# A decoder layer on one core: the last projection loaded in the dense stage, other slots for the expert weights, an earlier root, and the last block by row tile

## The chip, the cores and the metric

One core of a Trainium2 chip runs the whole layer. The metric is the device time of one execution in microseconds; the kernel is timed as a whole, with its transfers. TensorE multiplies, VectorE and ScalarE work element by element, GpSimd has two small operations here, and SyncE issues every transfer.

## The reference

The layer takes 256 tokens of width 2048 through two token mixers in parallel (HGRN2, a gated linear recurrence, and MoBA, block attention), a mixture of 32 experts, and a per-layer embedding gate (PLE). All is float32.

```python
h = rmsnorm(x, norm_mix_g)
proj = h @ w_in                       # 2048 x 11264
...                                   # o_hgrn, o_moba from the parts of proj
merged = sigmoid(gate_a) * (o_hgrn @ w_up_hgrn) + sigmoid(gate_b) * (o_moba @ w_up_moba)
x = x + merged @ w_out
x = x + hier_moe(rmsnorm(x, norm_ffn_g), ...)   # top group, top 2 of its 8 experts, per token
hp = rmsnorm(x, norm_ple_g)
x = x + sigmoid(hp @ w_ple_gate) * (p @ w_ple_proj)
return rmsnorm(x, norm_final_g)
```

An expert is `(silu(x @ w_gate) * (x @ w_up)) @ w_down` with three weights of 4 MB each. The "last projection" of the title is `p @ w_ple_proj`: p is 256 x 256, the weight 256 x 2048 (2 MB). It needs nothing of the layer.

## The kernel before

**Dense stage** (bites 0 to 239). The weights of the input, up and output projections come from HBM as halves of 2 MB into a ring of three buffers (line 295; a half waits until the one three before it is used up). A half holds four bites of 128 x 1024. For each bite ScalarE writes the high part (`hi`, line 431, a copy to fp32r) and VectorE the remainder (`lo_dense`, line 757); TensorE then makes three products, high x high, low x high and high x low (lines 1261 to 1263), for two halves of the inner dimension and two row tiles of 128 tokens: 12 products a bite. A block is 512 output columns, 8 bites long (4 in the up projections). Its two sums stand in two PSUM banks (`acc`), so that the next block starts only when the last one has been evacuated. The first block also has the turning of x on its path: `turned_hi` and `turned_lo` write the high and low parts of the normalised input and take the first eight bites between (lines 448 to 457 and 744 to 752). The mean square of x, for the RMS factor, is taken by ScalarE at bites 8 and 9 (`squares`, line 398), and its root at bite 10 (`root`, line 422), ahead of the first evacuation (`evacuate`, line 474), which applies the factor.

**Routing gap.** After the last dense bite the router's logits are made, VectorE picks group and experts in a chain of small operations (lines 975 to 1011), TensorE counts the tokens of each expert with seven small products (lines 1419 to 1425), and VectorE makes the first selection of rows.

**Expert passes.** A pass serves one window of up to 32 tokens of one expert; here there are 32 passes. In a pass TensorE multiplies with the gate slab (`half_hidden`, line 1449), adds the rows of the pass before into place (`combine`, line 1477; VectorE adds them to y, line 1113), multiplies with the up slab (1449 again), gathers the tokens of the next pass (`dispatch`, line 1434), folds partial sums (1456), turns the window (1442) and multiplies with the down slab (line 1508). Passes 0 and 1 are written out, the others run in a loop on every engine. The slabs lie in fixed slots: in the loop gate in `slot_e` (half of the arena), up in `slot_b` (ring buffer 2 and the bites' high parts), down in `slot_a` (ring buffers 0 and 1). SyncE issues the next gate slab when this pass's gate products are done (line 302), and up and down in the same manner (lines 305, 308), always in the order gate, up, down. Between pass 1 and pass 2 the last projection is made: SyncE loads its weight and p into `hT_all` (lines 343, 344) after the up products of pass 1, ahead of pass 2's up and down slabs; TensorE makes eight results of 512 columns (`project`, line 1517), ScalarE copies them out (line 646).

**PLE stage.** 32 bites again, four blocks of 8, both row tiles side by side in each bite. `gate` work of a block: ScalarE's sigmoid (line 696), three VectorE operations for each row tile (lines 1165, 1167, 1172), ScalarE's partial squares (line 414). After the last block come root, reciprocal, the final scaling of row tile 0 by VectorE (line 1177) and of row tile 1 by ScalarE (line 704), and two stores of 1 MB (line 373).

The lines that the rest speaks of:

```python
pe.wait_ge(s["rows_act"], m * 2 + 2)   # combine, v == 0: both of ScalarE's row copies
AT_SQUARES = (8, 9)                   # the bites at which x is squared
ple_ring = [hT_all[:, 0:4096], hT_all[:, 4096:8192], arena[:, 4096:8192]]
```

## Time and profile before

| | |
|---|---|
| median of 3 runs | 1796.99 us (1796.84 to 1797.42) |
| the profiled execution | 1796.21 us, span of its trace 1794.4 us |
| TensorE busy | 1630.7 us, 91% of the span |
| VectorE, ScalarE busy | 790.4 us (44%), 522.8 us (29%) |
| moved by DMA | 556.92 MB, mean 310 GB/s |
| mean granted clock of TensorE | 0.953 |

The times in rows are microseconds from the start of the span, unless marked ns. PE is TensorE, PEld its weight loads, DVE VectorE, ACT ScalarE, SP SyncE. In a matmul row "out<-in" names the tiles; DMA share is the busy share of the core's 16 DMA engines. The granted clock is a share of 2.4 GHz. Matmuls overlap, so a row's duration of one is longer than the distance between two.

### The profile page before, as it was taken

The page shows a single profiled execution, that of the slowest core. Times are in us where ns is not written, and L with a number is a line of the kernel's source. Part 1 is how long each engine was busy: PE and PEld are TensorE (multiplying, and loading weights), DVE is VectorE, ACT ScalarE, POOL GpSimd, SP SyncE. Part 2 cuts the span into 40 slices and gives each one's busy share as a digit, 9 for nine tenths or more (in the row PEclk, how much of TensorE's full clock was granted, in tenths as well). Part 3 has the DMA queues.
Part 4 walks back from the last instruction along what each step waited for, and adds up shares of the span by engine and source line. Part 5 has one row for each costly group of instructions (what it writes and reads, how often), then busy time and mean ns, then how long its engine had stood idle before and what let it go on. Part 6 is the DMA issues. An engine that isn't in the chain of part 4 may idle for free.

```text
span 1794.4 us, 21452 instructions
## 1 busy us (share of the span) xinstructions
PE 1630.7 (91%) x8810; PEld 992.4 (55%) x8810; DVE 790.4 (44%) x1130; ACT 522.8 (29%) x747; POOL 7.6 (0%) x6
## 2 busy tenths in 40 slices
PE   7999999999999999899897889888888888887997
PEld 6888888888888888633332333232323333333585
DVE  4456666555554665442332323233333323232564
ACT  6543334445544444321111111111111010111364
POOL 0000000000010000000000000000000000000000
PEclk9999999999999999899998989898899889998999
DMA  8453444454455566589999999999999999999751
GB/s 313 178 187 141 150 179 166 163 188 165 164 222 201 188 252 271 234 342 377 432 432 432 432 432 431 432 432 432 431 432 432 432 431 432 432 430 432 316 200 49
DMA packets 26910, 556.92 MB, mean 310 GB/s; under 512 B 3056, under 2 KB 3184, under 8 KB 5232
## 3 DMA queue, kind: packets, MB, share of 16 engines
q1 hardware_dynamic: 26864, 556.25, 75.0%
q8 instruction: 35, 0.57, 0.1%
q14 instruction: 11, 0.09, 0.0%
HBM read 554.14 MB, written 2.10 MB: 310 GB/s over the span
## 4 chain that ended last, share of the span: by engine, by line
PE 57%; DMA 38%; ACT 2%; DVE 1%; issue 1%; SPq 0%; DVEq 0%; ACTq 0%
DMA arena<-in_w_gate 37%; PE acc L1261 12%; PE acc L1263 12%; PE acc L1262 12%; PE acc L1449 9%; PE big L1261 2%; PE big L1263 2%; PE big L1309 2%; PE big L1262 2%; PE big L1477 1%; PE big L1508 1%; DMA ring<-in_halves 1%; PE big L1517 1%; PE mid L1434 1%; ACT bite_hi L431 1%
## 5 line engine op out<-in xcount | busy, mean ns | idle before, releaser
L757 DVE TENSOR_TENSOR bite_lo<-ring,bite_hi 128x1024 fp32r<-128x1024 f32 x240 | 295.0, 1245 | 220.9 <-ACT bite_hi L431 220.2
L431 ACT ACTIVATE bite_hi<-ring 128x1024 fp32r<-128x1024 f32 x240 | 253.5, 1060 | 297.0 <-PE acc L1263 288.6
L1261 PE MATMUL acc<-bite_hi,hT_hi 128*128 128x512 f32 x832 | 328.9, 395 | 6.8 <-ACT work L474 3.3
L1263 PE MATMUL acc<-bite_lo,hT_hi 128*128 128x512 f32 x832 | 324.7, 390 | 0.0
L1262 PE MATMUL acc<-bite_hi,hT_lo 128*128 128x512 f32 x832 | 324.6, 390 | 0.0
L1113 DVE TENSOR_TENSOR y_all<-y_all,big 128x512 f32<-128x512 f32 x248 | 170.4, 688 | 263.0 <-PE big L1477 263.0
L1449 PE MATMUL acc<-arena,small 128*32 128x512 f32 x1024 | 150.8, 744 | 107.4 <-DMA arena<-in_w_gate 104.8
L1477 PE MATMUL big<-work,small 128*128 128x512 f32 x512 | 228.6, 599 | 1.2 <-ACT work L631 1.2
L1261 PEld LDWEIGHTS acc<-bite_hi,hT_hi 128*128 128x128 f32 x832 | 156.9, 189 | 41.5 <-DVE bite_lo L757 9.6
L1263 PEld LDWEIGHTS acc<-bite_lo,hT_hi 128*128 128x128 f32 x832 | 156.6, 188 | 33.0
L1262 PEld LDWEIGHTS acc<-bite_hi,hT_lo 128*128 128x128 f32 x832 | 156.9, 189 | 31.2
L1477 PEld LDWEIGHTS big<-work,small 128*128 128x128 f32 x512 | 94.5, 190 | 134.7 <-issue 132.6
L1508 PE MATMUL big<-slot_a,small 128*32 128x512 f32 x992 | 143.3, 730 | 19.6 <-DVE small L1099 10.8
L1449 PEld LDWEIGHTS acc<-arena,small 128*32 128x32 f32 x1024 | 36.4, 132 | 220.5 <-DMA arena<-in_w_gate 130.2
L1449 PE MATMUL acc<-slot_b,small 128*32 128x512 f32 x992 | 112.9, 595 | 0.0
L1105 DVE COPY work<-big 128x512 f32<-128x512 f32 x64 | 41.2, 686 | 158.6 <-PE big L1508 158.6
L614 ACT ACTIVATE small<-acc 128x512 f32<-128x512 f32 x32 | 19.1, 598 | 313.9 <-PE acc L1449 313.9
L631 ACT ACTIVATE work<-big 128x512 f32<-128x512 f32 x64 | 34.7, 595 | 199.0 <-PE big L1508 199.0
L1508 PEld LDWEIGHTS big<-slot_a,small 128*32 128x32 f32 x992 | 36.5, 129 | 101.7 <-issue 101.7
L609 ACT ACTIVATE small<-acc 128x512 f32<-128x512 f32 x32 | 19.1, 597 | 225.9 <-PE acc L1449 225.9
L1449 PEld LDWEIGHTS acc<-slot_b,small 128*32 128x32 f32 x992 | 29.4, 109 | 78.8 <-issue 78.0
L1434 PE MATMUL mid<-xtok,small 128*32 128x512 f32 x528 | 65.0, 611 | 1.6 <-DVE small L1025 1.6
(253 smaller groups left out, 1383.9 us busy)
## 6 DMA issues: line engine op xcount, KB each, us to landing
arena<-in_w_gate SPq DMA_DIRECT2D x31, 4096.0 KB, 23.6
slot_a<-in_w_down SPq DMA_DIRECT2D x31, 4096.0 KB, 23.6
slot_b<-in_w_up SPq DMA_DIRECT2D x30, 4096.0 KB, 22.8
ring<-in_halves SPq DMA_DIRECT2D x59, 2048.0 KB, 7.8
hT_all<-in_halves SPq DMA_DIRECT2D x6, 2048.0 KB, 8.5
arena<-in_w_up SPq DMA_DIRECT2D x1, 4096.0 KB, 18.5
slot_b<-in_w_gate SPq DMA_DIRECT2D x1, 4096.0 KB, 12.3
hT_all<-in_w_up SPq DMA_DIRECT2D x1, 4096.0 KB, 21.7
```

Source lines behind the costliest of these rows:

```text
L431: nc.scalar.activation(bite_hi[:, BITE * buf:BITE * (buf + 1)], src, ACT.Copy).then_inc(hi_ready, 1)
L757: tt(bite_lo[:, at], ring[g // PER_HALF % RING][:, quarter:quarter + BITE], bite_hi[:, at].bitcast(F32), ALU.subtract).then_inc(lo_ready, 1)
L1105: nc.vector.tensor_copy(y_sb[:, 512 * k:512 * (k + 1)], big[:, 512 * k:512 * (k + 1)])\
L1113: tt(ys, x_t[v % 2][:, w] if first else ys, big[:, 512 * (v % 4):512 * (v % 4 + 1)], ALU.add)\
L1261: mm(dst, x_hi, y_hi, start=start, stop=False)
L1262: mm(dst, x_lo, y_hi, start=False, stop=False)
L1263: return mm(dst, x_hi, y_lo, start=False, stop=stop)
L1309: ins = mm(big[:, P * m:P * (m + 1)], k_h[:, h, P * b:P * (b + 1)], q_h[:, h, P * b:P * (b + 1)], start=True, stop=True)
L1434: ins = mm(mid[WIN * q:WIN * (q + 1), 512:1024], sel[:, t, :], x_t[t][:, 512 * q:512 * (q + 1)], start=t == 0, stop=t == 1)
L1449: ins = mm(bank[rows, :], win[:, k, :], w[:, FE * k:FE * (k + 1)], start=k < TILES, stop=k >= DC - TILES)
L1477: mm(big[:, 512 * (v % 4):512 * (v % 4 + 1)], sel_T[:, t, :], y_sb[:, 512 * n:512 * (n + 1)], start=True, stop=True).then_inc(s["filled"], 1)
L1508: ins = mm(big[rows, 512 * n:512 * (n + 1)], hid[:, c, :], w_d[:, D * c + 512 * n:D * c + 512 * (n + 1)], start=True, stop=True)
```

## The change

What it does:

- The weight of the last projection is loaded in the dense stage, behind the first half of the output projection, into a buffer of its own (`proj_all`, in the place of `y_all`), and p after it, over the masks and the rotary tables; y lies in ring buffer 0. The constants come in three transfers instead of two.
- Results 0 and 1 of the projection are made in the routing gap, results 2 to 7 before pass 16, between two loops (`PROJECT_AT`). The counting products wait as before, but five of them release the next step and two have a semaphore and a bank of their own.
- In the loop down slabs go to `slot_c` (`hT_all`), up and gate slabs as before. Pass 2's up slab waits for pass 1's gate products, its down slab for pass 1's up products.
- `combine` waits for one row copy at a time.
- x is squared at bites 5 and 6, inside block 0; the root stands at the end of `turned_hi`, and a dummy operation brings the Silu table behind it.
- The last PLE block is done for row tile 0 first and then for row tile 1, with all its eight bites kept; each row tile has its own mean, root, scaling and store. Row tile 1 is scaled in two parts (1280 columns by VectorE, 768 by ScalarE) and stored in two.

```diff
+PROJECT_AT = EXPERTS // 2
+ROWS_FROM = 2
+LAST = N_PLE * IN_BITES - BUFS
-AT_SQUARES = (8, 9)
+AT_SQUARES = (5, 6)
+BY_DVE = 1280
-        ple_ring = [hT_all[:, 0:4096], hT_all[:, 4096:8192], arena[:, 4096:8192]]
-        times_g = ring[0][:, :]
+        ple_ring = [arena[:, 0:4096], arena[:, 4096:8192], ring[1][:, :]]
+        times_g = hT_all[:, 0:HALF]
...
+        def ple_bite(b):
+
+            if b < LAST:
+                at = slice(BITE * ((DENSE + b) % BUFS), BITE * ((DENSE + b) % BUFS + 1))
+                return bite_hi[:, at], ple_lo[:, at]
+            at = slice(BITE * (b - LAST), BITE * (b - LAST + 1))
+            return bite_lo[:, at], last_lo[:, at]
...
@@ SyncE @@
+                if h == FIRST_OUT // PER_HALF:
+
+                    sp.dma_start(proj_sb, ple_proj).then_inc(s["proj_in"], 16)
+                    sp.wait_ge(s["mx_ready"], 2)
+                    sp.dma_start(p_T, pt).then_inc(s["proj_in"], 16)
...
             load_gate(2, slot_e, e_in)
+            sp.wait_ge(gate_done, 2)
+            load_up(2, slot_b, b_in)
             sp.wait_ge(up_done, 2)
-            sp.dma_start(proj_sb, ple_proj).then_inc(s["proj_in"], 16)
-            sp.dma_start(p_T, pt).then_inc(s["proj_in"], 16)
-            load_up(2, slot_b, b_in)
-            load_down(2, slot_a, a_in)
+            load_down(2, slot_c, c_in)
...
-            for t in range(TT):
-                sp.wait_ge(s[("fin_dve", "fin_act")[t]], 1)
-                sp.dma_start(ov[t], times_g[:, t * D:(t + 1) * D]).then_inc(s["stored"], 16)
+            sp.wait_ge(s["fin_dve"], 1)
+            sp.dma_start(ov[0], times_g[:, 0:D]).then_inc(s["stored"], 16)
+            sp.wait_ge(s["fin_dve"], 2)
+            sp.dma_start(ov[1][:, 0:BY_DVE], times_g[:, D:D + BY_DVE]).then_inc(s["stored"], 16)
+            sp.wait_ge(s["fin_act"], 1)
+            sp.dma_start(ov[1][:, BY_DVE:D], times_g[:, D + BY_DVE:2 * D]).then_inc(s["stored"], 16)
@@ ScalarE @@
+                    if n == 0 and j % 2 and j // 2 in AT_SQUARES:
+                        squares(AT_SQUARES.index(j // 2))
...
             turned_hi(0, learnt("g_mix"))
+            root(0)
+            nc.scalar.activation(stat[:, 145:146], stat[:, 144:145], ACT.Silu)
...
-                if g in AT_SQUARES:
-                    squares(AT_SQUARES.index(g))
-                if g == AT_SQUARES[1] + 1:
-                    root(0)
+                if g == IN_BITES - 1 + LAG:
                     act.wait_ge(s["r0_ready"], 1)
...
+            projected_out(0)
+            projected_out(1)
...
-            with act.Fori(2, passes) as m:
+            with act.Fori(2, PROJECT_AT) as m:
+                expert(m)
+            for v in range(2, 8):
+                projected_out(v)
+            with act.Fori(PROJECT_AT, passes) as m:
                 expert(m)
...
-            root_table()
-            part_of_x4(N_PLE - 1)
-            root(3)
+            for t in range(TT):
+                gate(2 * N_PLE - 2 + t)
+                root_table()
+                act.wait_ge(s["p_out"], 2 * N_PLE - 1 + t)
+                part_squares(2, 2 * N_PLE - 2 + t)
+                last_root(t)
+                if t == 0:
+                    nc.scalar.activation(stat[:, 147:148], stat[:, 144:145], ACT.Sigmoid)
@@ VectorE @@
             turned_lo(0, learnt("g_mix"))
-            dve.wait_ge(consts_in, 16)
+            mean_squares(0)
+            factors(0)
+            dve.wait_ge(consts_in, 32)
...
@@ TensorE @@
+            pe.wait_ge(s["proj_in"], 32)
+            project(0)
+            project(1)
...
-                    pe.wait_ge(s["rows_act"], m * 2 + 2)
-                if v == 2:
-                    pe.wait_ge(s["rows_dve"], m * 2 + 2)
+                if v < 2:
+                    pe.wait_ge(s["rows_act"], m * 2 + (ROWS_FROM + v + 1))
+                elif v < 4:
+                    pe.wait_ge(s["rows_dve"], m * 2 + (ROWS_FROM + v - 1))
...
+            with pe.Fori(2, PROJECT_AT) as m:
+                expert(m, steady, (m * 16, m * 16, m * 16))
+            pe.wait_ge(s["rows_act"], 2 * PROJECT_AT + ROWS_FROM)
+            pe.wait_ge(s["rows_dve"], 2 * PROJECT_AT + ROWS_FROM)
+            for v in range(2, 8):
+                project(v)
             pe.wait_ge(s["proj_out"], 8)
+            with pe.Fori(PROJECT_AT, passes) as m:
+                expert(m, steady, (m * 16, m * 16, m * 16))
...
+            for b in range((N_PLE - 1) * IN_BITES):
...
+            for t in range(TT):
+                for b in range((N_PLE - 1) * IN_BITES, N_PLE * IN_BITES):
+                    if t == 0:
+                        pe.wait_ge(lo_ready, DENSE + b + 1)
+                    ple_products(b, t)
```

## Rows read from the trace of the kernel before

**Rows 1.** The page: shares of the chain by line; one group of instructions.

```profile
DMA arena<-in_w_gate 37%; PE acc L1261 12%; PE acc L1263 12%; PE acc L1262 12%; PE acc L1449 9%; PE big L1261 2%; PE big L1263 2%; PE big L1309 2%; PE big L1262 2%; PE big L1477 1%; PE big L1508 1%; DMA ring<-in_halves 1%; PE big L1517 1%; PE mid L1434 1%; ACT bite_hi L431 1%
...
L631 ACT ACTIVATE work<-big 128x512 f32<-128x512 f32 x64 | 34.7, 595 | 199.0 <-PE big L1508 199.0
```

**Rows 2.** The chain of waits in time: start us, us, what.

```profile
50.40 0.23 PE acc L1262
...
784.27 7.06 PE big L1477 x16
...
795.27 1.85 PE mid L1434 x16
...
804.98 13.99 PE big L1517 x32
...
819.60 1.18 issue
...
847.41 20.54 DMA arena<-in_w_gate
```

**Rows 3.** Windows: us, busy by engine (instructions), granted clock, DMA share, GB/s.

```profile
769.10:795.00 25.90, 25.40 (x183) 9.98 (x176) 11.80 (x27) 5.05 (x10) 0.00 (x0) 1.00 0.78 325
795.00:824.60 29.60, 25.85 (x135) 11.05 (x135) 3.71 (x10) 7.70 (x15) 0.00 (x0) 1.00 0.88 364
868.00:1655.00 787.00, 666.35 (x4050) 245.69 (x4050) 249.53 (x490) 92.56 (x189) 0.00 (x0) 0.91 1.00 432
```

**Rows 4.** DMA issues: count, KB each, median us from issue to landing.

```profile
arena<-in_w_gate SPq DMA_DIRECT2D x31, 4096.0 KB, 23.6
...
hT_all<-in_w_up SPq DMA_DIRECT2D x1, 4096.0 KB, 21.7
```

**Rows 5.** Timeline of SyncE at the first passes: start us, us, the transfer issued.

```profile
747.41 1.58 SPq L305 DMA_DIRECT2D hT_all<-in_w_up  x1
768.81 0.33 SPq L308 DMA_DIRECT2D arena<-in_w_down  x1
...
794.97 0.33 SPq L343 DMA_DIRECT2D hT_all<-in_ple_proj  x1
...
824.63 0.35 SPq L302 DMA_DIRECT2D arena<-in_w_gate  x1
```

**Rows 6.** Windows of the routing gap.

```profile
750.30:754.70 4.40, 0.02 (x1) 0.00 (x0) 3.76 (x19) 1.14 (x2) 0.00 (x0) 0.74 0.90 387
754.70:763.00 8.30, 6.68 (x30) 3.66 (x30) 3.23 (x16) 1.04 (x6) 0.00 (x0) 0.52 1.01 434
```

**Rows 7.** Timeline of TensorE in the loop; in brackets idle time before.

```profile
1101.36 3.64 PE L1449 MATMUL acc<-arena,small 128*32 128x512 f32 x32 [2.75 <-DMA arena<-in_w_gate]
```

**Rows 8.** Timeline of all engines at the end of block 0.

```profile
38.65 1.27 ACT L474 ACTIVATE work<-acc,stat 128x512 f32<-128x512 f32 x2
...
39.48 0.77 PE L1261 MATMUL acc<-bite_hi,hT_hi 128*128 128x512 f32 x1 [2.77 <-ACT work L474]
```

**Rows 9.** Timeline of all engines in pass 0, at the folds.

```profile
774.34 1.08 PE L1456 MATMUL mid<-cst,small 128*128 128x32 f32 x8
...
775.09 1.28 ACT L619 ACT_TABLE_LOAD   x1
```

**Rows 10.** Timelines of VectorE, ScalarE and SyncE in the last block.

```profile
1763.73 2.35 DVE L764 TENSOR_TENSOR ple_lo<-hT_all,bite_hi 128x1024 fp32r<-128x1024 f32 x2
...
1781.87 0.69 ACT L696 ACTIVATE ring<-big,stat 128x512 f32<-128x512 f32 x1 [0.67 <-PE big L1263]
1782.57 1.28 ACT L403 ACT_TABLE_LOAD   x1
...
1784.74 0.63 ACT L414 ACTIVATE ring<-y_all 128x512 f32<-128x512 f32 x1
...
1786.33 2.00 ACT L704 ACTIVATE ring<-ring,stat 128x2048 f32<-128x2048 f32 x1 [0.23 <-DVE stat L731]
...
1787.64 1.05 SPq L373 DMA_DIRECT2D out<-ring  x2
```

211 lines of the change are left out of this document (112 added, 99 removed).

## The prediction

> **What bounds the kernel now.** I read the chain of waits first: 37% of the span hangs on one kind of transfer, the experts' gate weights; nearly all the rest is TensorE at the split-precision products (lines 1261 to 1263) [rows 1]. In order of time the chain shows three stages: TensorE at the dense products to about 747 us, a start-up of the expert passes to 868, and then, from pass 4 to pass 31, gate loads with a few matmuls between them, of which the first stands for the 28 [rows 2]. The windows settle what kind of wait that is: from 868 to 1655 the DMA engines are busy all the time at 432 GB/s [rows 3]. A pass reads three slabs of 4096 KB, 12.58 MB, which at 432 GB/s is 29.1 us, 9.71 us a slab. So TensorE's work in that loop is free, bytes are not, and the start-up costs whatever the stream is not moving there. From 769 to 795 it ran at 325 GB/s and from 795 to 824.6 at 364 [rows 3]. The SyncE issues say why. Pass 1's gate and up weights are landed at 769.1 (747.41 + 21.7) [rows 4, 5]; the next load is issued at 768.81, a bare moment before; pass 2's gate slab follows when pass 0's up matmuls are through, and then nothing until 794.97, when the PLE projection (2 MB, and 0.26 MB of p with it) goes ahead of two expert slabs; and pass 3's gate slab is issued at 824.63 only, since TensorE sits 14 us in that projection first [rows 2, 5]. The end, after 1781.8, is a tail of small operations and a store.
>
> **The change, part by part.** The sum is made against the profiled execution: span 1794.4, its own time 1796.2; the median of the runs is 0.8 higher.
>
> *The weight stream (the big term).* The projection's 2.36 MB move to the dense stage, there costing TensorE nothing if the ring keeps ahead: the load goes behind the first half of the output projection. A half is 4 bites and a bite is 12 products of 0.227 us each in the chain [rows 2], 2.72 us, so 10.9 us of matmuls per half against 4.9 us of transfer; 5.5 us more once is absorbed. The wait for the second max (mx_ready) ahead of p's load is long satisfied, so nothing queues behind it on SyncE. Pass 2's up slab is now issued when pass 1's gate matmuls end (before: its up matmuls, and behind the projection), its down slab no longer after the projection. The stream then has always something queued: up(2) is issued by 784.3 (pass 1's combine follows its gate matmuls there [rows 2]), while gate(2) ends at 769.1 + 2 x 9.71 = 788.5; down(2) by 795.0, where the projection was issued, against up(2)'s end at 798.2. The next test is gate(3), which needs gate(2)'s matmuls. These start at 820.8 before (819.60 + 1.18) and at 806.2 at the latest without the 14.6 us from 804.98 to 819.60 [rows 2]; gate(3) is thus issued by 824.6 - 14.6 = 810.0, less what the routing gap gives (3.4, below), 806.6, against 807.9 when down(2) ends. An idle queue needs 769.1 - 19.4 - 747.0 = 2.6 us ahead. So 0.7 us may be lost here and at up(3); from gate(4) on the lead only grows. Gate(4) lands at 769.1 + 8 x 9.71 = 846.8 instead of 847.41 + 20.54 = 867.95 [rows 2]: 21.1 us, less 0.7: **-20.4**. All passes after it are bound by the stream in both kernels, so the whole of it arrives at the last gate slab, and the PLE stage follows from there. Bounds: -16 (no gain in the gap, and a lead missed at each of three loads) to -21.5.
>
> *The routing gap.* Before, TensorE idles 4.4 us there and then runs 14 counting and 16 dispatch instructions at a mean granted clock near 0.5, 6.7 us busy [rows 6], where a dispatch at the full clock takes 1.85 us [rows 2]. Now two projections (1.75 us each, 13.99 / 8) fill 3.5 of the 4.4 us, end before the one-hots are there, and leave the clock at its upper level; four of the 14 instructions no longer stand before the wait. So the 6.7 us become half, 3.4 us less for TensorE: used above as lead and worth nothing more, since the stream is the bound. If the clock stays low, only the four instructions (0.9) are gained. ScalarE's two copies (0.6 each) end about when the exponentials are asked for.
> The row shows the clock near 0.5, its 1.2 GHz level, right after idling. The Trainium skill ("TensorE: Matmul & The Clock Gate", Part 1) has the array throttled by default and released by activity; by that rule the projections keep the counts at 2.4 GHz, and if they did not count as activity, pass 0 would start 2.5 us later and the time be 0.5 to 2 us longer. The trace has the 14 us of projections followed by matmuls at the full clock.
>
> *The pause in mid-loop.* Before pass 16 TensorE waits for the rows (two copies of 0.6 to 0.7, 1.4), does six projections (10.5), waits for the last copy and restarts (0.6 + 1.2): 13.7 us. It idles 2.75 us before a gate slab anyway [rows 7], so pass 16 begins 11 us late. A gate load is issued 23.6 us before it lands [rows 4], of which 9.7 + 2.6 it needs itself: 11.3 us cover. Just hidden; each pass regains at least 2.75. I take **+0.3**; with the cover gone every microsecond beyond it is paid once, bounds 0 and +6.
>
> *The slots, y in the ring, the finer rows waits.* Nothing in the loop, where TensorE waits for DMA. After the last pass the first combine waits for one of two row copies of 0.6 us [rows 1]: **-0.5**.
>
> *The root in block 0.* ScalarE is busy without a break from the second half's landing to the first evacuation at 38.65, for which TensorE waits 2.77 us [rows 8]. Squares, square-root table and Silu table all stood in that stretch and still do; only the order changes. Added: a dummy of 0.2, and the wait for the mean, which now stands right behind the last bite of block 0: VectorE must subtract that bite first (1.2) and scale. If the root's table load runs while its operation waits, that wait is covered. It does so at 775.09, where a table loads although the folds it waits for are written only to about 775.4 [rows 9]. So +0.45, and one more constants transfer ahead of the second half, +0.15: **+0.6**; bounds -0.5 and +3 (wait uncovered, and more products at 1.2 GHz).
>
> *The last PLE block by row tile.* Row tile 0 alone takes 1.36 us a bite, but VectorE makes bites at 1.2 us and starts the fourth only at 1763.73, when six gating operations are through [rows 10]. TensorE reached the block at 1760.0 (E = 1781.83, just before the gating of tile 1 at 1781.87, less 8 x 2.72), wants the fourth bite at 1764.1 and gets it at 1764.9: +0.85. Bites 28 to 31 wait for no buffer and keep ahead. After the last matmul (E) before: the table load at E + 0.74, squares of tile 1 at E + 2.9, final scaling at E + 4.5, 2.0 long, stores from E + 5.8, end at E + 12.6 [rows 10]. Now tile 0 is scaled and stored under tile 1's matmuls. Gating needs no turn behind tile 0's, so squares start at the table's end, E + 2.2, scaling at E + 3.8, and takes 0.9 for its 1280 and 768 columns. Then one MB is stored, not two: 6.76 us from the first issue to the end less 1.05 MB at 432 GB/s, 4.3, from E + 4.7. The end is E + 9.0, a gain of 3.6; with the 0.85, **-2.7**; bounds -3.6 and -0.5 (three more waits of VectorE, or the two parts' stores one after the other).
> The table load is 1.28 us and its user starts 0.02 later [rows 10]. The Trainium skill ("ScalarE: Activation LUTs", What ACT_TABLE_LOAD costs) puts a drain of about 1.38 us beside it; by that the squares would start at E + 3.6 and the time be 1.4 us longer. The trace disagrees at this very load.
>
> **Sum.** -20.4 + 0.3 - 0.5 + 0.6 - 2.7 = -22.7: span 1771.7, time 1773.5, and beside the median **1774.3**.
>
> **Rivals.**
> 1. *The start-up passes stay late.* TensorE does not gain in the gap, and gate(3), up(3) and down(3) each miss their turn: -16 in place of -20.4, **1778.7**. For it: the lead is 1.3 us where 2.6 are needed. Against: each slab is slack by itself after gate(4).
> 2. *The mid-loop pause starves the stream*: 13.7 us less 2.75 leaves 11 against 11.3. If up or down slabs have 3 to 5 us less cover than the gate's, +3 to +6, **1778.5**. Against: TensorE would be warm after the projections, where it is often at the lower clock.
> 3. *Slower than before.* The down slabs go into hT_all now, next to the arena's gate slabs. Should the stream run below 432 GB/s there, each of 28 passes pays. It decides from 22.7 us over 816 us, 2.8%, 420 GB/s; at 408 a pass is 30.8 us, +48, **1822**. Against: the up slab of pass 1 went into hT_all at the full rate (two slabs in 21.7 us) [rows 4].
> 4. *The change does not fill the stream*: the loads are bound to come late and only the 2.36 MB (5.5 us), the tail and the small terms count: 1797.0 - 5.5 - 2.7 + 0.1, **1788.9**.
>
> **How the numbers follow.** Forecast 0.66, rivals 0.13, 0.15, 0.03, 0.03. The forecast's own range, from the root and tail bounds, is 1771 to 1777.5; with rivals 1 and 2, 1770.5 to 1781.5. Less than 0.2% either way (3.6 us) is what a measurement of this kernel can't tell from no change; faster 0.96, same 0.01, slower 0.03.
>
> **What would show it.** Right: 430 GB/s or more from 770 on; pass 4's gate slab lands near 847; one issue of the projection near the output stage, none after; a granted clock of 1.00 in the counts; a gap before pass 16 without a dip of DMA; the first store over before the last matmul ends; 9 us from there to the end. Wrong: a stretch under 400 GB/s after pass 2 (rival 1), a dip near 1200 (2), slabs over 9.8 us all through the loop (3), or TensorE idle for over 3.5 us before block 1.

## The result, and the profile after

The changed kernel runs in 1774.36 us (median of 4 runs, 1769.99 to 1775.78), the kernel before in 1796.91 us (4 runs, 1793.9 to 1797.42): a ratio of 0.9877, 95% interval 0.986 to 0.9894. It is faster by 1.2%. The forecast was 1774.3. The profiled execution took 1773.86 us, its span is 1772.0, against 1794.4: 22.4 us less.

The page of the kernel after, its header and the head of the chain; the second line answers to the first of [rows 1]:

```profile
span 1772.0 us, 21497 instructions
...
DMA arena<-in_w_gate 34%; PE acc L1318 12%; PE acc L1320 12%; PE acc L1319 12%; PE acc L1518 10%; PE big L1547 2%; PE big L1578 2%; PE big L1366 2%; PE big L1318 2%; PE big L1319 2%; PE big L1320 2%; DMA hT_all<-in_w_down 1%; DMA ring<-in_halves 1%; PE mid L1503 1%; PE big L1477 1%
```

The line of the projections (now L1477) still has its 1%: they are still done, but no load waits for them at the start. The chain in order of time (start us, us, what), to be read against [rows 2]:

```profile
827.93 21.64 DMA arena<-in_w_gate
...
1168.28 21.34 DMA hT_all<-in_w_down
1194.88 10.55 PE big L1477 x24
```

Pass 4's gate slab lands at 827.93 + 21.64 = 849.57, where it landed at 867.95. The windows of the same stretches as in [rows 3] (us, busy by engine, granted clock, DMA share, GB/s):

```profile
769.10:795.00 25.90, 25.40 (x180) 9.90 (x172) 10.33 (x24) 5.58 (x10) 0.00 (x0) 1.00 0.99 424
795.00:824.60 29.60, 28.57 (x214) 12.70 (x214) 10.42 (x21) 4.55 (x10) 0.00 (x0) 1.00 1.00 422
868.00:1636.00 768.00, 654.13 (x3960) 241.91 (x3959) 242.21 (x477) 93.51 (x190) 0.00 (x0) 0.92 1.00 432
```

325 GB/s became 424 and 364 became 422, and from 868 on the stream runs at 432 as before. SyncE's own timeline shows why, as in [rows 5]:

```profile
619.19 0.43 SPq L336 DMA_DIRECT2D proj_all<-in_ple_proj  x1
...
766.80 0.33 SPq L325 DMA_DIRECT2D arena<-in_w_down  x1
...
792.95 0.33 SPq L325 DMA_DIRECT2D hT_all<-in_w_down  x1
805.11 0.35 SPq L319 DMA_DIRECT2D arena<-in_w_gate  x1
```

and the DMA issues' view, asked for two of these alone, the load at 766.80 and the one at 805.11, gives the time to landing in its last column, as in [rows 4]:

```profile
arena<-in_w_down SPq DMA_DIRECT2D x1, 4096.0 KB, 13.2
...
arena<-in_w_gate SPq DMA_DIRECT2D x1, 4096.0 KB, 14.6
```

The projection is loaded at 619, under dense matmuls. Pass 2's down slab is asked for at 792.95 with no projection in front of it, and pass 3's gate slab at 805.11 instead of 824.63. Pass 1's down slab (issued at 766.80) landed at 780.0 and pass 3's gate slab at 819.7. The forecast had named 430 GB/s or more from 770 on as a sign of being right; that sign was missed by a little (424 and 422).

**Where the 22.4 us came from**, each term from the two traces:

| stretch | before | after | measured | forecast |
|---|---|---|---|---|
| start to the issue of pass 1's gate load | 747.04 | 747.22 | +0.2 | +0.6 |
| from there to pass 4's gate slab landed | 120.9 | 102.35 | -18.6 | -20.4 |
| pass 4's to pass 31's gate slab | 787.2 | 787.0 | -0.2 | +0.3 |
| pass 31's gate slab to the first PLE product | 37.6 | 36.2 | -1.4 | -0.5 |
| first PLE product to the last (E) | 89.1 | 90.3 | +1.2 | +0.85 |
| E to the end | 12.6 | 9.0 | -3.6 | -3.6 |

The forecast for the span was -22.7, so it was met to 0.3 us, but not by six right terms: the stream brought 1.8 less than forecast and the small terms brought some 1.5 more between them.

### The profile page after: what moved, and what is told of

Same layout as the page of the kernel before. It is cut to its first block, busy times and chain, and to the rows that moved or that the text cites. A ratio compares the mean times of both kernels' runs of the same rounds, so it can differ in the third digit from the quotient of the medians.

```text
span 1772.0 us, 21497 instructions
## 1 busy us (share of the span) xinstructions
PE 1624.3 (92%) x8810; PEld 990.2 (56%) x8810; DVE 791.8 (45%) x1136; ACT 524.3 (30%) x753; POOL 7.6 (0%) x6
## 4 chain that ended last, share of the span: by engine, by line
PE 60%; DMA 36%; ACT 2%; DVE 1%; issue 1%; SPq 0%; DVEq 0%; ACTq 0%
DMA arena<-in_w_gate 34%; PE acc L1318 12%; PE acc L1320 12%; PE acc L1319 12%; PE acc L1518 10%; PE big L1547 2%; PE big L1578 2%; PE big L1366 2%; PE big L1318 2%; PE big L1319 2%; PE big L1320 2%; DMA hT_all<-in_w_down 1%; DMA ring<-in_halves 1%; PE mid L1503 1%; PE big L1477 1%
## 5 line engine op out<-in xcount | busy, mean ns | idle before, releaser
L1161 DVE TENSOR_TENSOR ring<-ring,big 128x512 f32<-128x512 f32 x248 | 170.4, 687 | 250.9 <-PE big L1547 250.9
L1578 PE MATMUL big<-hT_all,small 128*32 128x512 f32 x960 | 134.5, 711 | 18.6 <-DVE small L1147 11.4
L667 ACT ACTIVATE work<-big 128x512 f32<-128x512 f32 x64 | 34.7, 594 | 193.4 <-PE big L1578 193.4
L1578 PEld LDWEIGHTS big<-hT_all,small 128*32 128x32 f32 x960 | 34.3, 126 | 94.9 <-issue 94.9
## 6 DMA issues: line engine op xcount, KB each, us to landing
arena<-in_w_gate SPq DMA_DIRECT2D x31, 4096.0 KB, 23.6
slot_b<-in_w_up SPq DMA_DIRECT2D x30, 4096.0 KB, 22.8
slot_b<-in_w_gate SPq DMA_DIRECT2D x1, 4096.0 KB, 12.2
```

Source lines behind the costliest of these rows:

```text
L1161: tt(ys, x_t[v % 2][:, w] if first else ys, big[:, 512 * (v % 4):512 * (v % 4 + 1)], ALU.add)\
L1578: ins = mm(big[rows, 512 * n:512 * (n + 1)], hid[:, c, :], w_d[:, D * c + 512 * n:D * c + 512 * (n + 1)], start=True, stop=True)
```

## The experiments

Each is an edit of the changed kernel, run on the chip: the first eight once each, the last four in four or five executions. The changed kernel's own executions reach from 1769.99 to 1777.9 us, so a single total says little about 2 or 3 us, and the traces are compared stretch by stretch. Two words are used from here on. The *lead* of a load is how long before the end of the load ahead of it SyncE issues it; the *distance* is the time between their landings. With work queued the distance is 9.7 us, as 4.19 MB at 432 GB/s asks for. Both come from SyncE's timeline and the landing times of the DMA view. The *start-up* is the stretch from the issue of pass 1's gate load to the landing of pass 4's gate slab.

### The two causes in the stream, one at a time

First the projection's loads go back behind pass 1's up matmuls, with the slabs of pass 2 behind them, while all eight projections are done in mid-loop:

```
-                if h == FIRST_OUT // PER_HALF:
-                    sp.dma_start(proj_sb, ple_proj).then_inc(s["proj_in"], 16)
...
-            sp.wait_ge(gate_done, 2)
+            sp.wait_ge(up_done, 2)
+            sp.dma_start(proj_sb, ple_proj).then_inc(s["proj_in"], 16)
+            sp.dma_start(p_T, pt).then_inc(s["proj_in"], 16)
             load_up(2, slot_b, b_in)
-            sp.wait_ge(up_done, 2)
             load_down(2, slot_c, c_in)
```

> The changed kernel with the loads of the last projection (2.36 MB) back between pass 2's gate and up slabs and pass 2's up slab waiting for pass 1's up products again; all eight projections are made before pass 16, none in the routing gap. So TensorE's pause stays out of the start-up, the bytes and the order of the loads are as before. My theory (two causes that do not add): pass 4's gate slab lands near 861.7 us (up(2) at 813.1, four slabs after it at 9.7 and one late issue), 12 later than in the changed kernel (849.6), and 6 earlier than in the kernel before (867.95); time 1786 to 1789. Rival (the pause of TensorE is the whole loss, the bytes hide in it): 851 or earlier. Rival (only the bytes count): 849.6 + 5.5 = 855.

1788.62 us, beside 1794.6 for the kernel before on the same chip. Pass 4's gate slab, issued at 841.01, lands 22.8 us later at 863.8. The other half of the change: the loads stay early, the eight projections go back between pass 1 and pass 2.

```
-PROJECT_AT = EXPERTS // 2
+PROJECT_AT = 2
...
-            project(0)
-            project(1)
...
-            for v in range(2, 8):
+            for v in range(8):
                 project(v)
```

> The changed kernel with all eight projections between pass 1 and pass 2, as before the change; the loads stay as in the changed kernel (projection loaded in the dense stage, up(2) and down(2) early), and the routing gap is idle. My theory: gate(3) can't be issued until pass 2's gate products are done, about 824 us, so the stream stands still from 809 to 826 and pass 4's gate slab lands at 867 to 868, as in the kernel before: the early loads alone buy nothing, time 1791 to 1794. Rival (the gain is the bytes and the order): it lands near 855 to 858, time 1780 to 1783.

1793.22 us; pass 4's gate slab lands at 870.5. SyncE's timelines of the two, first of the kernel with the loads put back:

```profile
796.28 0.33 SPq L360 DMA_DIRECT2D proj_all<-in_ple_proj  x1
...
797.12 0.43 SPq L322 DMA_DIRECT2D slot_b<-in_w_up  x1
797.60 1.06 SPq L325 DMA_DIRECT2D hT_all<-in_w_down  x1
808.43 0.35 SPq L319 DMA_DIRECT2D arena<-in_w_gate  x1
```

and of the kernel with the projections put back:

```profile
785.65 0.33 SPq L322 DMA_DIRECT2D slot_b<-in_w_up  x1
796.29 0.33 SPq L325 DMA_DIRECT2D hT_all<-in_w_down  x1
825.53 0.35 SPq L319 DMA_DIRECT2D arena<-in_w_gate  x1
```

With the loads back, the queue runs dry ahead of 796.28 and then has 2.36 MB and two slabs at once; pass 3's gate load follows with a lead of 16.6 us. With the projections back, pass 2's loads are in time and pass 3's gate load isn't (lead -12.2, distance 24.4).

Both kernels have the change's other parts, so the start-up is compared by itself: 120.9 us before the change, 116.7 with the loads put back, 124.8 with the projections put back, 102.4 with neither. Pass 4's gate slab came 2 us or more later than the two expectations said (863.8 for 861.7, 870.5 for 868). The early loads alone buy nothing. (Of the 3.9 us that this kernel is worse than before, 2.7 stand already at pass 1's down load, which comes 24.5 us after the gate load in place of 21.8, ahead of anything that the two differ in; that is the clock of the dispatch and of the gate products, below.) The projections' move alone buys 4.2, both together 18.6, and the gains don't add. The rows fit the reading that a slab is as late as the later of its two causes makes it. One start-up of the same code differs from another by up to 4.2 us (below). So the 14 us and more that each half lacks to the whole are clear, while the 4.2 and the 3.9 against the kernel before are no larger than that spread.

### The routing gap left idle

All eight projections in mid-loop, none in the gap.

```
             pe.wait_ge(s["proj_in"], 32)
-            project(0)
-            project(1)
```

> The changed kernel with no projection in the routing gap (TensorE idle there, 4.4 us) and all eight before pass 16. My theory: the counts run at the lower clock again, pass 0's gate products begin 1 us later than 763.10, the next loads are issued 1 us later, and pass 4's gate slab lands 0.5 to 1.5 us after 849.6; the longer pause before pass 16 makes TensorE 11 us late, still about covered, 0 to 2 us: time +0.5 to +3.5. Rival (start of pass 0 doesn't matter since the queue is full): lands at 849.6, time within 1 us.

1775.53 us. TensorE's timeline of the gap (start us, us, form, in brackets the idle time before), first in this kernel:

```profile
752.91 0.64 PE L1483 MATMUL big<-cst 128*128 128x32 f32 x2 [4.40 <-DVE small L1052]
...
756.80 3.64 PE L1498 MATMUL mid<-xtok,small 128*32 128x512 f32 x16 [0.69 <-DVE small L1070]
```

then in the changed kernel:

```profile
750.32 3.68 PE L1477 MATMUL big<-proj_all,p_T 128*128 128x512 f32 x8
754.89 0.41 PE L1488 MATMUL big<-cst 128*128 128x32 f32 x2 [0.89 <-DVE small L1054]
...
757.73 3.19 PE L1503 MATMUL mid<-xtok,small 128*32 128x512 f32 x16 [1.10 <-DVE small L1072]
...
763.10 7.07 PE L1518 MATMUL acc<-arena,small 128*32 128x512 f32 x64 [0.78 <-DVE small L1109]
```

The projections do halve the counts: one pair starts 0.22 us behind the other, where it was 0.43. But the dispatch, right behind them, is at the low clock again: 3.19 us, where 1.85 is its length at the full clock. Without the projections pass 1's down slab is issued at a lead of -2.4 and comes 15.9 us after the slab ahead of it; with them 2.4 and 10.8. From the landing of pass 1's up slab to that of pass 4's gate slab it takes 84.2 us, in the changed kernel 80.3. The total shows 1.7 of these 3.9 (1775.53 against the profiled 1773.86). Pass 1's gate load was issued 2.0 us earlier in this execution, ahead of anything that the edit touches, and the last gate products ran at the high clock; against that, the pause of eight projections lost 1.5 us at pass 17's up slab (lead 2.2, distance 11.2). And 3.9 is the distance to one execution: the start-up took 106.0 us here, and between 101.3 and 105.5 in the nine profiled executions with the two projections in the gap and the same code from there to pass 4. So filling the gap is worth 0.5 to 4.7 us there.

### One more matmul to hold the clock

An unused product of 512 columns between the counts and the dispatch.

```
             mm(total, ones, both[:, 1, :], start=False, stop=True).then_inc(s["totals_ready"], 1)
+            mm(acc[1][:, 0:512], ident, x_t[0][:, 0:512], start=True, stop=True)
```

> The changed kernel with one more fp32 matmul of 512 columns (result not used, 0.87 us) on TensorE between the counting products and the dispatch of pass 0, where it idles 1.1 us. Theory: the granted clock stays at its upper level, the dispatch takes 1.85 us instead of 3.25, down(1) is issued 1.3 us earlier (765.5), and since every load of the start-up has more lead, pass 4's gate slab lands 1 to 1.6 us before 849.6. Rival 1: it is the small counting products that let the clock fall, one matmul doesn't help, and the dispatch stays over 3 us. Rival 2: the lead was enough, the losses of the stream there are its own, and the slab still lands at 849.6.

1775.45 us. TensorE's timeline of this kernel:

```profile
754.58 0.48 PE L1494 MATMUL big<-small,cst 128*128 128x32 f32 x2
754.87 2.06 PE L1495 MATMUL acc<-xtok,cst 128*128 128x512 f32 x2
756.86 2.54 PE L1504 MATMUL mid<-xtok,small 128*32 128x512 f32 x16
```

The added product itself ran at the low clock, 2.06 us. The granted clock fell in the last of the counts, 0.48 against 0.39, before there was any idle time to fill. So the reading "the 1.1 us of idle time between them costs the clock" falls. Ahead of the fall TensorE did the projections, was idle for 0.9 us and did fourteen counting products; no run tells which of these the fall goes with. The first rival is borne out in that the added product didn't help. The dispatch took 2.54 us and not over 3, but began 0.8 us later. Pass 0's gate products start 16.02 us after pass 1's gate load is issued (15.88 in the changed kernel): nothing gained.

### The pause in mid-loop, made longer

The six projections are done twice before pass 16.

```
+            for v in range(2, 8):
+                for k in range(2):
+                    mm(p_bank(v), p_T[:, k, P * (v % 2):P * (v % 2 + 1)],
+                       proj_sb[:, k, 512 * (v // 2):512 * (v // 2 + 1)], start=k == 0, stop=k == 1)
             for v in range(2, 8):
                 project(v)
```

> The changed kernel with the twelve matmuls of the six projections before pass 16 done twice (the first time without use), 10.5 us more. TensorE is then about 18 us late at pass 16's gate slab instead of 7.5. Theory A (a load must be issued 2.6 us before the queue is empty, my figure in the forecast; cover 11.3 us): the stream loses 6 to 7 us there. Theory B (it needs 5 to 6 us, since loads issued 4.1 to 4.3 us ahead in the start-up still lost 0.6 to 0.8 us): the stream loses 9 to 10 us. Theory C (the pause is never covered): it loses over 15. Nothing else of the kernel moves.

1778.52 us. TensorE at the pause in this kernel:

```profile
1196.88 10.54 PE L1595 MATMUL big<-proj_all,p_T 128*128 128x512 f32 x24 [1.50 <-DVE work L1153]
1207.26 10.46 PE L1477 MATMUL big<-proj_all,p_T 128*128 128x512 f32 x24
1219.17 3.64 PE L1518 MATMUL acc<-arena,small 128*32 128x512 f32 x32 [1.45 <-ACT proj_all L621]
```

its window across the pause (columns as above):

```profile
1190.00:1232.00 42.00, 39.00 (x152) 14.97 (x156) 7.81 (x15) 4.94 (x9) 0.00 (x0) 0.96 0.78 330
```

and the same two of the changed kernel:

```profile
1194.88 10.54 PE L1477 MATMUL big<-proj_all,p_T 128*128 128x512 f32 x24 [1.50 <-DVE work L1153]
1206.86 3.64 PE L1518 MATMUL acc<-arena,small 128*32 128x512 f32 x32 [1.45 <-ACT proj_all L621]
```

```profile
1190.00:1232.00 42.00, 38.49 (x230) 14.94 (x226) 11.17 (x24) 7.77 (x15) 0.00 (x0) 1.00 1.01 435
```

The pause of 13.5 us leaves the stream at 435 GB/s. With 10.5 us more it falls to 330: pass 17's gate load is issued at 1223.01, 6.1 us after the slab ahead of it had landed, and its distance is 19.6, so 9.9 us are lost, and pass 4's slab to pass 31's takes 796.5 in place of 787.0. That is theory B of the three: of 10.5 added microseconds all but 0.6 to 1 are paid. But the cover isn't the same in every execution. Without the added products the lead at pass 17's gate load would have been 4.4 here; in the changed kernel it was 8.0, and 7.3 at the up slab, since TensorE came to the pause 3.6 us earlier against the stream. The loop shows why: TensorE's wait for a gate slab is 1.8 to 6.0 us from pass to pass, and here it was 5.99 in pass 15 with the down products at the low clock (5.33 us), where the changed kernel has 2.02 and 3.64.

### The last block with its row tiles side by side

```
-            for t in range(TT):
-                for b in range((N_PLE - 1) * IN_BITES, N_PLE * IN_BITES):
+            for b in range((N_PLE - 1) * IN_BITES, N_PLE * IN_BITES):
+                for t in range(TT):
                     ple_products(b, t)
```

> The changed kernel with the last PLE block's two row tiles side by side again; tails per row tile and own stores stay. Theory: TensorE no longer stands still at the fourth bite (1.1 us back), but tile 0's sigmoid, squares, root and table loads now stand before tile 1's sigmoid, about 3.6 us after the last matmul, so the end comes 12 to 13 us after the last matmul instead of 8.97, in sum +2 to +3 us. Rival (the order of the tiles matters little, the gain is the smaller last store): the end 9 to 10 us after the last matmul, time 0 to 1 us less.

1777.12 us, and 12.6 us from the last product to the end, as before the change. The stores in this kernel's SyncE timeline, then the tail of the changed kernel by ScalarE and SyncE, which answers to [rows 10]:

```profile
1766.46 0.34 SPq L393 DMA_DIRECT2D out<-hT_all  x1
1770.97 0.34 SPq L395 DMA_DIRECT2D out<-hT_all  x1
```

```profile
1763.07 0.69 ACT L711 ACTIVATE ring<-big,stat 128x512 f32<-128x512 f32 x1 [5.85 <-PE big L1320]
1763.77 1.28 ACT L427 ACT_TABLE_LOAD   x1
1765.07 0.20 ACT L427 ACTIVATE stat<-stat 128x1 f32<-128x1 f32 x1
...
1766.81 0.94 ACT L751 ACTIVATE hT_all<-hT_all,stat 128x768 f32<-128x768 f32 x1 [0.23 <-DVE stat L1230]
...
1757.25 0.34 SPq L393 DMA_DIRECT2D out<-hT_all  x1
1767.72 0.34 SPq L395 DMA_DIRECT2D out<-hT_all  x1
```

In the changed kernel the first row tile is stored from 1757.25 on, 5.8 us before the last product ends (1763.03), and that store has landed at 1761.2. Side by side both stores come behind it. From the first PLE product to the last it takes 89.1 us, as before the change, against 90.3: TensorE's stall goes too. So the order by row tile wins 3.6 us at the end and costs 1.2 ahead of it.

### The root of block 0 where it was

`AT_SQUARES` back to bites 8 and 9, root and table behind them, as before the change.

> The changed kernel with squares and root of the first RMS norm back at bites 8 to 10. ScalarE has no free stretch between the landing of the second half and the first evacuation in either order, so my theory: the first evacuation 0.1 to 0.2 us earlier than 38.82, block 1 starts at about 39.5 instead of 39.62, time the same within 0.3 us of trace. Rival (the earlier root frees the evacuation): block 1 starts over 1 us later.

1776.9 us. From the landing of the second half (ScalarE's first bite of it) to block 1's first product it takes 16.36 us, as in the kernel before; 16.51 after the change. So the step costs 0.15. The rest of this run's time is no part of it: its dense stage, from block 1 to pass 1's gate load, took 708.8 us, and between 705.9 and 707.6 in other executions with the same dense stage. The rows of ScalarE in the changed kernel:

```profile
33.00 1.28 ACT L448 ACT_TABLE_LOAD   x1
34.35 0.20 ACT L448 ACTIVATE stat<-stat 128x2 f32<-128x2 f32 x1
...
38.82 1.25 ACT L505 ACTIVATE work<-acc,stat 128x512 f32<-128x512 f32 x2
```

### VectorE's and ScalarE's order around the last block

The second row tile of block 2 is gated behind the last bite's split, and ScalarE's squares of that block with it.

```
-                    for t in range(TT):
-                        gated_rows(2 * ((b - LAG) // IN_BITES) + t)
+                    gated_rows(2 * ((b - LAG) // IN_BITES))
+                    if b - LAG < (N_PLE - 1) * IN_BITES - 1:
+                        gated_rows(2 * ((b - LAG) // IN_BITES) + 1)
+                if b == N_PLE * IN_BITES - 1:
+                    gated_rows(2 * N_PLE - 3)
```

> The changed kernel with VectorE's three gating operations for row tile 1 of PLE block 2, and ScalarE's squares of that block, after the splitting of the last bite, and not before that of the fourth bite of the last block. Theory: the fourth bite's low part is ready by 1.1 us earlier, TensorE has no gap of 1.02 us in that block (43.81+0.23 to 45.06 in the changed kernel's trace), the block takes 21.8 us and the whole kernel 1.0 to 1.1 us less. Rival: the gap moves to a later bite, 0 to 0.3 us less.

1775.34 us. From pass 31's gate slab to the last product: 125.3 us, against 126.5, the 1.0 that TensorE's stall at the fourth bite costs and 0.2 more. The stall in the changed kernel:

```profile
1743.81 0.39 PE L1320 MATMUL big<-ple_lo,h_hi 128*128 128x512 f32 x1
1745.06 0.50 PE L1318 MATMUL big<-bite_hi,h_hi 128*128 128x512 f32 x1 [0.85 <-DVE ple_lo L810]
```

Start to start it is 1.25 us where 0.23 is the step, so 1.02. The total doesn't show the gain: in this execution pass 1's down slab was issued with a lead of 0.1 (distance 13.0), and behind the pause in mid-loop another 1.6 us went (below).

### A control and three further edits

On one chip, with the kernel before at 1795.79 us (9 runs, 1791.9 to 1797.15): the changed kernel again.

> The changed kernel once more, as a control on the same chip as the three kernels beside it, with its unchanged code. Theory (where the granted clock is low ahead of a slab decides which loads come with less than some 3.7 us of lead, so that equal code moves by some microseconds): a median between 1770 and 1777, and loads of pass 1 to 3 or of pass 17 whose lead differs from the first profile's (2.4 us at the third slab of pass 1) while the dispatch's and the products' durations differ with them. Rival (the spread has nothing to do with the stream): landing distances as in the first profile, 10.8 us at the third slab of pass 1 and 29.1 us from pass to pass, whatever the total.

1776.08 us (4 runs, 1774.61 to 1777.9), ratio to before 0.9893, interval 0.9877 to 0.9908. Its window from the end of the counts on, 6.68 us long, and the same stretch of the changed kernel's first profile, where everything stands 1.81 us later (columns as above):

```profile
754.61:761.29 6.68, 4.86 (x22) 1.42 (x21) 2.78 (x13) 0.60 (x1) 0.00 (x0) 0.54 0.98 422
```

```profile
756.42:763.10 6.68, 4.07 (x23) 1.13 (x22) 3.51 (x15) 0.60 (x1) 0.00 (x0) 0.74 0.98 422
```

The granted clock is 0.54 here and 0.74 there; over the counts it is 1.00 in both. The dispatch took 3.64 us against 3.19, and pass 0's gate and up products together 8.60 against 7.07, so that pass 1's down load was issued 22.0 us after its gate load, not 19.6. The start-up took 105.2 us in place of 102.35: the same code, 2.9 us apart. (Pass 1's gate slab also landed 1.9 us later here, so that its down load still had a lead of 1.8 against 2.4, and the same distance of 10.8.) The nine profiled executions with this start-up code agree: where pass 1's down load is issued 19.6 to 20.0 us after the gate load, in six of them, the start-up takes 101.3 to 102.4 us; with 21.8, 22.0 and 23.5 it takes 103.6, 105.2 and 105.5, and in these three the dispatch took 3.64 us and the gate and up products 8.35 to 10.05.

The next edit puts the constants behind the second dense half:

```
-            sp.dma_start(cst[:, 0:early], consts[:, 0:early]).then_inc(consts_in, 16)
-            sp.dma_start(cst[:, late:N_CONST], consts[:, late:N_CONST]).then_inc(consts_in, 16)
...
-                if h == 0:
+                if h == 1:
+                    sp.dma_start(cst[:, 0:early], consts[:, 0:early]).then_inc(consts_in, 16)
+                    sp.dma_start(cst[:, late:N_CONST], consts[:, late:N_CONST]).then_inc(consts_in, 16)
                     sp.dma_start(work[:, 0:7 * P], masks).then_inc(masks_in, 16)
```

> The two loads of constants that aren't needed at the start and the load of the masks (192 + 220 + 448 KB) are issued behind the second dense half instead of ahead of it. If the DMA engines carry the first halves in the order of issue at the 365 to 430 GB/s of that stretch, the second half lands 2.0 to 2.3 us earlier and the whole dense stage with it: block 1 and the issue of pass 1's gate load move by -1.9 us, and the total by the same. If the start is bound by TensorE's turns of x and by block 0's clock instead, block 1 moves by less than 0.5 us and the total stays where the control is.

1769.75 us (4 runs, 1769.4 to 1770.67), 6.3 less than the control. ScalarE's first bite of the second half, in this kernel and then in the changed one:

```profile
20.90 1.06 ACT L455 ACTIVATE bite_hi<-ring 128x1024 fp32r<-128x1024 f32 x1 [3.11 <-DMA ring<-in_halves]
```

```profile
23.11 1.06 ACT L455 ACTIVATE bite_hi<-ring 128x1024 fp32r<-128x1024 f32 x1 [5.24 <-DMA ring<-in_halves]
```

Block 1 starts at 37.42 (control 39.40): the -2.0 expected. Of the rest, 3.2 us lie in the start-up, where the dispatch took 3.19 and the gate and up products 7.07 in this execution, and 1.2 in the last pass. The control's start-up is one of the three late ones, and the changed kernel's first profile has 102.35 without this edit, so these 3.2 us are no proven gain of it; four runs of each don't settle it. Then the combine products first, from pass 20 on:

```
-            def expert(m, slots, landed_at, begin=False):
+            def expert(m, slots, landed_at, begin=False, rows_first=False):
...
+                if rows_first:
+                    for v in range(8):
+                        combine(m + (-1), v)
                 pe.wait_ge(s["win_ready"], m + 1)
...
-                if not begin:
+                if not begin and not rows_first:
...
+            with pe.Fori(PROJECT_AT + 4, passes) as m:
+                expert(m, steady, (m * 16, m * 16, m * 16), rows_first=True)
```

> From pass 20 on the eight combine products of the pass before (7.13 us) run ahead of the pass's gate products instead of behind them. In the changed kernel's last pass TensorE waits 4.31 us for the gate slab, then does 5.34 (gate), 7.13 (combine), 3.64 (up), 4.6 (dispatch and turns), and starts the down products at 1657.64, about 1.9 us behind the landing of the last down slab (some 1655.7). With the combine products ahead of the gate landing the last pass is bound by the landing alone: down products at the landing, -1.5 to -1.9 us, and the total by as much. If the reorder costs the loop more than its cover, the landing distance of the loop goes above 29.14 us and the total rises.

1770.73 us (4 runs, 1770.48 to 1775.01). The last pass on TensorE in this kernel:

```profile
1644.49 6.46 PE L1518 MATMUL acc<-slot_b,small 128*32 128x512 f32 x32 [3.66 <-DMA slot_b<-in_w_up]
...
1656.06 3.64 PE L1581 MATMUL big<-hT_all,small 128*32 128x512 f32 x32 [0.60 <-DVE small L1147]
```

The down products don't start at the slab's landing (1654.2) as expected, but 1.9 us behind it: the wait moved from before the gate products to before the up products, and behind it these ran at the low clock, 6.46 us. What is left is 34.7 us from the gate slab to the first PLE product, against 36.2 and, in the control, 36.9. The loop's distance stays as it was (786.9 from pass 4 to 31). A further 2.8 us of the difference to the control are in the start-up (102.4 against 105.2), which this edit doesn't touch. All together, with the pause split in two (four projections before pass 12, two before pass 20):

```
-            for v in range(2, 8):
+            for v in range(2, 6):
                 project(v)
...
+            for v in range(6, 8):
+                project(v)
```

> Four edits together: the constants behind the second dense half (-1.9), the combine products first from pass 20 on (-1.5 to -1.9), VectorE's gating of the second row tile of block 2 and ScalarE's squares behind the last bite's split (-1.0), and the mid-loop pause split in two, four projections ahead of pass 12 and two ahead of pass 20 (7.1 and 3.5 us of TensorE instead of 10.5; 0 to -1.6, the loss seen behind the single pause in four kernels). Sum against the control: -4.4 to -6.4 us, 1768 to 1770 where the control is at 1774. If the first slabs of passes 1 to 3 come with leads below 3.7 us (as at low clock in the dispatch), up to 3 us of it is lost again in either kernel. Behind both short pauses the landing distance should stay at 9.7 us per slab.

1766.39 us (5 runs, 1765.06 to 1769.97): 9.7 less than the control, ratio to before 0.984, interval 0.9827 to 0.9854. In the profiled execution (span 1766.3, control 1773.8) the 7.5 us come as -1.9 at the start, -3.7 between pass 1's gate load and pass 4's slab, +0.3 in the loop, -1.0 in the last pass and -1.2 in the PLE blocks. Nothing is lost behind the second short pause; the first is followed by one distance of 10.2. By the forecasts 4.4 to 6.4 were due. Outside the start-up, which none of the four edits changes, the profile shows 3.8: the last pass gave 1.0 and not 1.5 to 1.9, and splitting the pause gave nothing, since the control had lost nothing behind its single one. The 3.7 of the start-up are again the distance to the control's late one. Each of its five runs is below all eight of the changed kernel's, the highest by 0.02 us.

## Why the prediction was right, and where not

**The bound.** Right. The stream's rate, 432 GB/s, is the same in both loops, 787.2 and 787.0 us from pass 4's slab to pass 31's, and what the start-up won arrived at the end whole.

**The stream's term, -20.4: it was -18.6.** The mechanism is the one forecast. Pass 3's gate load was issued at 805.11, forecast 806.6, but by two errors that partly cancel: the gap gave 2.0 us and not 3.4 (below), and with the projections gone pass 2's gate products follow pass 1's down products 17.5 us earlier, not 14.6, since the waits of 1.5 and 1.8 us on either side of the projections went with them (the forecast had said "at the latest"). What failed is the step "an idle queue needs 2.6 us ahead". A load's distance against its lead, for some loads of the executions:

| lead, us | -12.2 | -6.1 | -2.4 | -1.1 | 0.1 | 0.3 | 1.8 | 2.4 | 3.6 | 4.2 | 5 and more |
|---|---|---|---|---|---|---|---|---|---|---|---|
| distance, us | 24.4 | 19.6 | 15.9 | 14.5 | 13.0 | 13.1 | 10.8 and 11.5 | 10.8 | 9.7 to 11.4 | 9.8 to 10.4 | mostly 9.7 |

With leads up to 2.5 us every load was late, and lead and distance sum to 12.2 to 14.4, mostly to 13.0 to 13.5. Against 9.7 that makes a need of 2.5 to 4.7 us, mostly 3.3 to 3.8. From 3.0 to 4.3 it scatters: between nothing and 1.7 us was lost. From 4.4 to 6.1 nothing was lost in any execution. (Pass 2's up slab is the exception above that: it lost up to 1.0 us at leads of 6.7 to 7.7, and no run shows why.) The forecast's 2.6 stand at the low end of the need. They had been taken from the latency of one load into an empty queue less two transfers. By its own rule the forecast would also have had to charge 1.3 us at pass 3's gate slab (2.6 less the lead of 1.3), not 0.7. And it never worked out the lead of pass 1's down slab, 0.3 us in the trace before: with 3.4 from the gap it would have been 3.7, with the 2.0 that came it was 2.4. Losses: 1.1 there, 0.7 and 0.8 at pass 3's gate and up slab (leads 4.2 and 4.1), 0.2 at pass 2's up slab, together 2.8 of which 0.7 was foreseen.

**The routing gap, -3.4: pass 0's gate products started 2.0 us earlier.** The step that failed is "leave the clock at its upper level" for the dispatch. The counts ran at 2.4 GHz, as forecast (granted clock 1.00), but behind them the granted clock was 0.74, and the dispatch took 3.19 us instead of 1.85. The Trainium skill ("TensorE: Matmul & The Clock Gate", Part 1) has activity release the throttle; the 3.68 us of projections ahead of counts at 0.39 a pair agree. It also says there that the number of slow products varies from run to run of one kernel; the two executions of the same code, at 0.74 and 0.54 in the same stretch, agree with that too. Here that goes with 2.9 us of start-up, since the products stand ahead of a load with a short lead. Rival 1, start-up passes late because TensorE gains little in the gap, thus happened in part in the profiled execution, 1.8 us of its 4.4, and at its full size in two others: start-ups of 105.2 and 105.5 us are 15.7 and 15.4 less than before, where the rival says 16.

**The pause, +0.3: nothing lost in this execution.** The pause itself was met (13.5 us, forecast 13.7), but not what it does to the stream. TensorE came 7.5 us late to pass 16's gate slab, not 11, because the 2.75 us of [rows 7] are no fixed wait: it is 1.8 to 6.0 from pass to pass. And that slab had been issued 25.2 us before its landing, not 23.6. So a lead of 8.0 was left at pass 17's gate load, where the forecast's figures leave 2.9. Two executions of the same loop code lost 1.1 (the added matmul) and 1.6 us behind the pause (the new order around the last block). In the latter pass 15's down products ran at the low clock, 5.34 us in place of 3.64, and pass 17's up load had a lead of 3.5 only, distance 11.3. So rival 2 is real at a quarter to four tenths of its size (4.2), and it comes and goes with TensorE's waits and clock ahead of the pause. The argument against it, that TensorE is warm behind the projections, looked at the wrong side of them.

**Root in block 0, +0.6: +0.15 to +0.2.** The table load at 33.00 ran while its operation waited for VectorE's mean, until 34.35, as [rows 9] had let expect, and took in the wait that had been priced beside it. The surcharge for the added constants transfer can't be seen either: the second half is there at 23.11 and was at 23.12.

**Finer rows waits, -0.5: -0.5.** The idle time ahead of the first combine is 0.71 in place of 1.20; no run takes this step back by itself. A further 0.9 us of the stretch were not forecast: the last gate products took 5.34 us instead of 6.21, by the granted clock of that execution alone.

**The last block, -2.7: -2.4.** The tail was met (9.0 from E to the end). The stall is 1.0 instead of 0.85. The first row tile's store is over before the last product ends, as forecast. The table load at 1763.77 lasts 1.28 us and its user starts at 1765.07. The Trainium skill ("ScalarE: Activation LUTs", What ACT_TABLE_LOAD costs) has a drain of some 1.38 us beside it; no gap of that kind stands in the rows here either, and the forecast that went by the rows holds.

**Rivals 3 and 4** fell with the windows: 432 GB/s with the down slabs in hT_all, and 424 where 325 had been.

**The number itself** had luck: its errors were +1.8, -0.4, -0.5, -0.9 and +0.3, and they cancel. The changed code's own spread, 1769.99 to 1777.9 over eight runs, is wider than each of them, so that 1774.3 against 1774.36 proves nothing.

## What to carry to other kernels

Where a stream of loads is the bound, write down for every load its lead over the one ahead of it, from the first on, and treat anything under some 4.4 us (at slabs of 4 MB, in this kernel) as not surely hidden; then look for the engine's work that the slot waits for, as that is what moves the lead. Here moving the work and moving the load ahead of it paid only together, as both feed the same queue. Small terms that a forecast gets right within 0.5 us are still no proof of it: compare stretch by stretch, as errors of both signs cancel in the total.

## What was not expected of the hardware

In the run with the added product the granted clock fell during the last of fourteen counting products of 32 columns, which took 1.6 us together (0.48 us against 0.39 for a pair, and the next product of 512 columns at half rate), although 3.7 us of projections had run 0.9 us before them. A wait of TensorE for a slab, 3.66 us, was followed by 6.46 us for products that otherwise take 3.64; in the changed kernel's loop waits of 6.0 us were followed by 5.9 to 6.2 us for such products and waits of about 2 us by 3.64. So moving a wait within a pass moves the slow products with it, and the reordered last pass won 1.5 us, the low end of what was expected. And a stream bound by DMA carries the clock's chance into its time: 2.4 us more on TensorE ahead of one load came out as a start-up 2.9 us longer.
